# The samples' output projection in four column groups of the array, one block before the last of a layer

**Trace summary.** How to read it: one execution, slowest core, us unless ns; L and a number is a source line. 1 busy time by engine, 2 the same in 40 slices (tenths; PEclk the granted TensorE clock), 3 DMA queues, 4 the chain that set the end, 5 groups by cost and what they waited for, 6 DMA issues and landing times.

```text
span 3018.6 us, 53805 instructions; the slowest of 8 cores (3003.7 to 3018.6 us)
## 1 busy us (share of the span) xinstructions
PE 2814.2 (93%) x18176; PEld 1548.8 (51%) x18176; DVE 1746.7 (58%) x4240; ACT 980.5 (32%) x2742; POOL 151.5 (5%) x286
## 2 busy tenths in 40 slices
PE   2899999998999999999889999999989999999898
PEld 2755555554446555555544655555544555454443
DVE  1146666665773466666667446666667445556667
ACT  1123333333431333333333233333333233333320
POOL 0000000000000000000000000000000000000000
PEclk8899999999999999999999999999999999999999
DMA  6243332334334433333253344444343444444342
GB/s 169 68 73 50 63 57 50 63 51 92 133 128 93 75 64 58 62 62 60 42 168 135 89 80 71 71 66 69 64 140 128 102 80 77 71 71 78 79 146 101
DMA packets 60379, 256.21 MB, mean 85 GB/s; under 512 B 6992, under 2 KB 12560, under 8 KB 47616
## 3 DMA queue, kind: packets, MB, share of 16 engines
q0 software_dynamic: 43680, 145.18, 28.9%
q1 hardware_dynamic: 14976, 101.10, 9.2%
q10 hardware_dynamic: 1456, 6.49, 0.7%
HBM read 356.19 MB, written 45.78 MB: 133 GB/s over the span
## 4 chain that ended last, share of the span: by engine, by line
PE 75%; DVE 14%; issue 5%; ACT 3%; DMA 3%; DVEq 1%; ACTq 0%; POOLq 0%
PE ps L449 45%; PE ps L558 18%; PE ps L505 3%; PE ps L674 3%; ACT sb_Sp L729 2%; DVE sb_Sp L896 2%; PE ps L493 2%; DVE sb_negm L901 2%; PE ps L520 2%; DVE sb_scr L1048 1%; DMA sb_bufB<-xin 1%; DVE sb_scr L1052 1%; ACT sb_scr L800 1%; DVE sb_Sp L907 1%; PE ps L472 1%
## 5 line engine op out<-in xcount | busy, mean ns | idle before, releaser
L449 PE MATMUL ps<-sb_bufA,sb_wbuf 128*128 128x512 bf16 (+5 forms) x4864 | 916.5, 346 | 16.4 <-DVE sb_bufB L1030 16.4
L449 PE MATMUL ps<-sb_bufB,sb_wbuf 128*128 128x512 bf16 (+5 forms) x4864 | 842.1, 328 | 23.6 <-DVE sb_bufA L1030 23.6
L449 PEld LDWEIGHTS ps<-sb_bufA,sb_wbuf 128*128 128x128 bf16 x4864 | 433.8, 98 | 449.2 <-issue 26.6
L449 PEld LDWEIGHTS ps<-sb_bufB,sb_wbuf 128*128 128x128 bf16 x4864 | 408.2, 98 | 420.9 <-issue 36.3
L729 ACT ACTIVATE sb_Sp<-sb_Sp,sb_negm 128x257 f32<-128x257 f32 x608 | 304.6, 503 | 866.6 <-DVE sb_negm L901 866.6
L904 DVE RECIPROCAL sb_rden<-sb_den 128x2 f32<-128x2 f32 x304 | 50.5, 166 | 393.5 <-ACT sb_Sp L729 393.5
L896 DVE SCALAR_TENSOR_TENSOR sb_Sp<-sb_dm,ps 128x256 f32<-128x256 bf16 x608 | 229.2, 419 | 55.0 <-PE ps L493 46.1
L558 PE MATMUL ps<-sb_wres,sb_bufB 128*128 128x512 bf16 (+1 forms) x1056 | 247.5, 385 | 9.3 <-DVE sb_bufB L1087 4.8
L737 ACT CAST sb_PTsb<-ps 128x512 bf16<-128x512 f32 x304 | 175.7, 578 | 213.3 <-PE ps L505 211.6
L1104 POOL DMA_DIRECT2D sb_wbuf<-win x208 | 110.3, 531 | 2550.7 <-PE ps L449 1731.2
L558 PE MATMUL ps<-sb_wres,sb_bufA 128*128 128x512 bf16 (+1 forms) x960 | 228.8, 390 | 7.9 <-ACT sb_bufB L858 4.4
(11 more groups left out here) (157 smaller groups left out, 2359.3 us busy)
## 6 DMA issues: line engine op xcount, KB each, us to landing
sb_wbuf<-win POOLq DMA_DIRECT2D x208, 512.0 KB, 5.3
sb_wres<-wout POOLq DMA_DIRECT2D x48, 512.0 KB, 7.6
xres<-sb_bufA SPq DMA_DIRECT2D x20, 1024.0 KB, 3.9
sb_bufB<-xres SPq DMA_DIRECT2D x18, 1024.0 KB, 4.9
sb_bufA<-xin SPq DMA_DIRECT2D x11, 1024.0 KB, 5.0
xres<-sb_bufB SPq DMA_DIRECT2D x10, 1024.0 KB, 3.9
sb_bufA<-xres SPq DMA_DIRECT2D x9, 1024.0 KB, 4.8
y<-sb_bufB SPq DMA_DIRECT2D x8, 1024.0 KB, 3.9
```

The source lines that it names most:

```text
L449: ins = h.matmul(ps[bank][:, 0:n], lhsT=w[:, kc, :], rhs=hcols(l, kc, s, n), start=(kc == 0), stop=(kc == 15))
```

**Timings so far.**

| | before |
|---|---|
| time, median of 3 runs | 3021.92 us |
| profiled execution: its own time | 3020.14 us |
| its span (slowest core; cores 3003.7 to 3018.6) | 3018.6 us |
| PE busy | 2814.2 us (93%) |
| DVE busy | 1746.7 us (58%) |
| chain of waits: PE, DVE | 75%, 14% |
| output projection matmuls (L558) on the chain | 18% |
| stores of y, 1024 KB each, issue to landing | 3.9 us |

**Computes.**

```python
def combine(x, o_att, o_conv, g_att, g_conv, w_out, ln_g, ln_b):
    mix = jnp.concatenate([o_att * jax.nn.silu(g_att), o_conv * jax.nn.silu(g_conv)], axis=-1)
    out = jnp.einsum('btm,md->btd', mix, w_out)          # 2048 x 2048
    return layer_norm(DEEPNORM_ALPHA * x + out, ln_g, ln_b)
```

**Patch.** The sample block becomes the last but one of a layer, and prompt block 11 the last. The samples' four quarters go into the four 32-partition groups of one PSUM bank (ZB[3]), chunk by chunk, so that each matmul addresses another group of 32 columns of the array. The split segments and the release of the ring buffers move to block 11. Casts and transposes of the two blocks before it are placed among block 11's eight segments. The pieces of the K projection are cut so that only the last needs block 11 (in the last layer 512, 384 and 144 columns instead of 512, 512 and 16; the same as before in the others).

```diff
 def kv_pieces(l):
-    return [(128 * l, 128)] + full_pieces(l)
+    c0 = 128 * (l + 1)
+    cut = c0 + 512 * ((NP - 128 - c0) // 512)
+    cut = cut if NT - cut <= 512 else NP - 128
+    return [(128 * l, 128)] + pieces(c0, cut) + [(cut, NT - cut)]
 ...
 def z_blocks(l):
-    return list(range(l + 1, NPB + 1))
+    return list(range(l + 1, NPB - 1)) + [NPB, NPB - 1]
 ...
 def z_segments(l, k):
+    if z_blocks(l)[k] == NPB:
+        return [(None, list(range(16)))]
 ...
             if l < DEPTH - 1:
-                wide = len(segs) == 8
-                if j == (3 if wide else 1):
-                    out.append(("LC", k - 1, l))
-                if j == (5 if wide else 3):
-                    out.append(("ZT", k - 1, l))
+                if len(segs) == 8:
+                    out += {1: [("LC", k - 2, l)], 4: [("ZT", k - 2, l)], 5: [("LC", k - 1, l)],
+                            7: [("ZT", k - 1, l)]}.get(j, [])
+                elif len(segs) == 4:
+                    out += {1: [("LC", k - 1, l)], 3: [("ZT", k - 1, l)]}.get(j, [])
 ...
 # TensorE, input of the next layer
-                    e.wait_ge("ht_copy", 2 * (first_block(l - 1) + z_blocks(l - 1).index(blk) + 1))
+                    order = z_blocks(l - 1)
+                    e.wait_ge("ht_copy", 2 * (first_block(l - 1) + max(order.index(b) for b in order if b <= blk) + 1))
 ...
 # TensorE, item Z
                         if first:
-                            if k >= 1:
+                            if blk == NPB:
+                                e.wait_ge("z_sum", 4 * K)
+                            elif blk == NPB - 1 and q < 3:
+                                e.wait_ge("z_sum", 4 * (K - 2) + q + 1)
+                            elif k >= 1:
                                 e.wait_ge("z_sum", 4 * (K - 1) + q + 1)
 ...
-                                e.wait_ge("gated", 2 * (steps0 + 7 * per_c + k + 1))
+                                e.wait_ge("gated", 2 * (steps0 + 7 * per_c + blk - l))
 ...
+                            if blk == NPB:
+                                for q4 in range(4):
+                                    ins = h.matmul(ps[ZB[3]][q4 * 32:q4 * 32 + nrow, :], lhsT=mcols(l, kc, c_lo, nrow),
+                                                   rhs=w[:, q4 * 512:(q4 + 1) * 512], start=(kc == 0), stop=(kc == 15))
+                                continue
                             ins = h.matmul(ps[ZB[q]][0:nrow, :], lhsT=mcols(l, kc, c_lo, nrow),
                                            rhs=w[:, q * 512:(q + 1) * 512],
                                            start=(first and kc == kcs[0]), stop=(final and kc == kcs[-1]))
-                            if blk == NPB and q == 3 and kc in RING_KC:
+                            if blk == NPB - 1 and q == 3 and kc in RING_KC:
                                 ins.then_inc(sems["wz_done"], 1)
                         if final:
-                            ins.then_inc(sems["pe_z"], 1)
+                            ins.then_inc(sems["pe_z"], 4 if blk == NPB else 1)
 ...
 # VectorE, item Z
-                        e.wait_ge("pe_z", 4 * K + q + 1)
-                        h.scalar_tensor_tensor(out=Z[0:nrow, q * 512:(q + 1) * 512], in0=Z[0:nrow, q * 512:(q + 1) * 512],
-                                               scalar=ALPHA, in1=ps[ZB[q]][0:nrow, :],
-                                               op0=ALU.mult, op1=ALU.add).then_inc(sems["z_sum"], 1)
-                        if q >= 1:
-                            e.wait_ge("z_sum", 4 * K + q)
-                            h.bn_stats(out=bnst[K % 2][0:nrow, q - 1, :],
-                                       in_=Z[0:nrow, (q - 1) * 512:q * 512]).then_inc(sems["z_stats"], 1)
+                        for q in range(4):
+                            if segs[j][0] not in (q, None):
+                                continue
+                            e.wait_ge("pe_z", 4 * K + q + 1)
+                            z = ps[ZB[3]][q * 32:q * 32 + nrow, :] if blocks[k] == NPB else ps[ZB[q]][0:nrow, :]
+                            h.scalar_tensor_tensor(out=Z[0:nrow, q * 512:(q + 1) * 512], in0=Z[0:nrow, q * 512:(q + 1) * 512],
+                                                   scalar=ALPHA, in1=z, op0=ALU.mult, op1=ALU.add).then_inc(sems["z_sum"], 1)
+                            if q >= 1:
+                                e.wait_ge("z_sum", 4 * K + q)
+                                h.bn_stats(out=bnst[K % 2][0:nrow, q - 1, :],
+                                           in_=Z[0:nrow, (q - 1) * 512:q * 512]).then_inc(sems["z_stats"], 1)
```

More of the change, by code:

```diff
@@ L923, in _ @@
                         segs = z_segments(l, k)
-                        q = segs[j][0]
-                        if q in [q2 for (q2, _) in segs[j + 1:]]:
+                        if segs[j][0] in [q2 for (q2, _) in segs[j + 1:]]:
                             continue
```

**Predicted.** TensorE was taken as the bound around each layer's end: 3.5 us gained a layer, 10.5 in three layers, plus 2.5 in the last, together 13, less 2 for the clock. Forecast 3011 us, between 3003 and 3022.

**Outcome.** The kernel needs nearly the same time, 0.24% less.

The changed kernel takes 3015.6 us (median) against 3021.57 before: a ratio of 0.9976, 95% interval [0.9966, 0.9986]. That is 4 to 10 us saved, faster but well within 2%. The medians are over all 13 runs of each kernel; the ratio leaves out those runs, five of the changed kernel's and two of the other's, in which the cores of a die had a lower granted clock.

A forecast was written before the change was run, and what follows sets the result against it.

The forecast's parts named there:

- no change beyond 2%: Whole kernel: chances 0.97 within 2%, 0.01 faster by over 2%, 0.02 slower by over 2%.
- The samples in four column groups: End of each layer: the samples' 64 matmuls take 3.5 to 5 us instead of 13.8, freeing 9 to 10 on TensorE.
- A stop of 4 to 5 us before block 11's fourth quarter: End of each layer: TensorE stands from near 904 until the samples' four sums, after block 10's norm, end at 908.6.
- A layer's end: First layer: ends near 923 instead of 927.0; 3.5 us gained after block 11's costlier transposes, 10.5 in three layers.
- The clock: Whole kernel: 2 us taken off because TensorE sometimes starts slow, perhaps after a wait (matmul of 631 ns against 379).
- The last layer: Last matmul moves up 3.6 us, the norm keeps its 8.2, the 1 MB store costs about 1 more: 2.5 gained.
- The way to slower: Samples still take 13.8 us and their sums stop TensorE too: about 2.2 lost a layer, 3031 us; chance 0.02 (over 2% slower).

**Why the prediction was right, and which term was too small.**

The kernel became 0.24% faster (0.14 to 0.34), 3015.6 us from 3021.57; forecast were 3011 us, 3003 to 3022, and no change beyond 2%. The main cause of so small a gain: at each layer's end the block of 16 sample rows, now between prompt blocks 10 and 11, frees 10.2 us of TensorE (its 64 matmuls take 3.6 us instead of 13.8). TensorE then stands 5.6 us, because the fourth quarter of block 11 (the last 512 of its 2048 output columns) needs the bank that holds the samples' results, and VectorE, which works in order, reads them only after block 10's norm. Behind the stop TensorE runs at the lower clock for 2.7 to 6.0 us, which costs another 1.0 to 2.7 us.

- The samples in four column groups were put at 3.5 to 5 us instead of 13.8. Measured 3.6, a factor of 3.8. The Trainium skill, "TensorEngine Tiling (Array Packing)", section "Theoretical Speedup", gives a tiling factor of 4, up to 4 times, for a dimension of at most 32; the trace agrees with its 3.8.
- A stop of 4 to 5 us before block 11's fourth quarter was forecast, because VectorE finishes block 10's norm before the samples' sums. Measured 5.6, from 907.7 to 913.3 in the first layer, for that reason: VectorE was busy for 5.5 us of it, and the wait ended on its last sum. TensorE came to the stop 0.7 us sooner than the forecast's sum had it, and the sums took 4.0 us from their start instead of 3.8.
- A layer's end, from the transposes of block 9 to the next layer's K projection, was to take 26.7 us instead of 30.7. Measured 28.0 on average. With the stop filled by matmuls without use, so that the clock stayed up, it was 26.10 on every core: the order of the work had been read rightly.
- The clock, for which 2 us were taken off the whole kernel, is the term that was too small. It costs 28.0 - 26.1 = 1.9 us at each of three layers' ends on average and 2.3 in the last layer (from the samples' first matmul to block 11's last it takes 25.5 us, and 23.2 with the stop filled): about 8 us. With the stop filled the kernel took 0.9944 of the time before, 10 us less than the changed kernel. The forecast had only seen that a matmul can take 631 ns instead of 379. The trace of the kernel before held a price, where the first output projection starts behind a stop of 4.5 us: on core 0 the 12 matmuls there take 5.3 us instead of 2.75, 2.5 us more, and an estimate from that row is 10 us for four such stops.

```profile
737.88 5.28 PE L558 MATMUL ps<-sb_wres,sb_bufB 128*128 128x512 bf16 x12 [4.53 <-ACT sb_bufA L858]
```

- The last layer was to gain 2.5 us: 3.6 on the matmuls less 1 for the larger store. Its matmuls gained 1.1, because the clock fell there too, and the store of 1 MB lost 1.7 against that of the samples' rows: 0.6 lost.
- Sum: 3 x (30.7 - 28.0) = 8.1 us at the layers' ends; the next layers give back 0.3 twice for the larger transposes of block 11, and the last gains 0.2, where the K projection is cut otherwise; with the 0.6 lost in the last layer 7.1 us, against the 4 to 10 measured.
- The way to slower, that the groups don't overlap, did not come about: 48 matmuls took 2.77 us.

That the stop is the main cause is shown from the other side too: with the samples' sums in another bank and block 10's cast moved ahead on ScalarE, TensorE had no such stop, and the layer's end took 21.3 to 22.9 us, the kernel 0.9916 of the time before (2997 us). Two waits of 0.7 to 1.6 us were left, and behind them the clock still fell on 13 of 16 ends of the first two layers. The bank alone did little (0.9960, not clear of noise against the changed kernel's 0.9976), for the stop moved to the transposes of block 10. And the groups alone, without the move, brought next to nothing (0.9986): there TensorE reached the next layer 2.6 to 5.0 us before its weights, whose buffers are released by the samples' first matmuls.

**What to carry to other kernels.**

When one engine's step is made shorter, list what the other engines still do in that stretch, each in its own order, and look for the first thing that the shortened engine must wait for: here VectorE's 12 us for each block, whatever its rows (a sum of 512 columns takes 0.69 us with 128 rows and with 16), led to a stop that, with the slow matmuls behind it, took back three quarters of what TensorE had saved. Charge a stop of TensorE twice, once for its length and once for the slow matmuls behind it, at a price read from a stop that the trace already has. When one wait is taken away, look for the next one on the same chain before counting the gain: against the changed kernel a bank alone gave 0.16%, which is not clear of noise, the bank and one moved cast 0.60%.

**What the runs showed of the hardware.**

- Behind every stop of 5.2 to 5.6 us at the end of a layer (32 in the changed kernel, 24 with the samples in a bank of their own) the granted clock was 0.50, the lower level of 1.2 GHz, and matmuls of 512 columns came every 0.43 us instead of 0.216; the clock was back 2.7 to 6.0 us after TensorE had started again. With matmuls in the stop it stayed at 1.00. The Trainium skill, "TensorE: Matmul & The Clock Gate", section "Why this matters for your kernels", names idle gaps between matmul bursts as what brings the clock back to half; the traces agree. How long the low clock lasted differed from layer to layer and from core to core with the same stop (a layer's end of 27.1 to 28.8 us), and no run here shows what decides it.
- Shorter waits brought the clock down in some cases and not in others. Behind two waits of 0.7 to 1.0 and 1.6 us, with short transposes between them, it fell at 13 of 16 ends of a layer (the bank and the moved cast). Behind stops of 2.6 to 5.0 us it fell at 19 of 24 (the groups alone), and one of 3.8 us left it up.
- Changing from full matmuls to column groups and back cost at most 0.3 us each: from the start of the last transpose to that of the samples' first matmul it took 0.37 us (0.15 in the kernel before), and from the samples' last start to block 11's first 0.31 to 0.54, where full matmuls follow each other at 0.216.
